# Second attention with scores from three products of rounded parts, shared values turned after their projection, and rotation halves swapped by transfers

## The edit

Four things are done, all in the mixing stage of the second block.

1. The scores of both attentions: the queries and keys (`qb`, `kb`, `qa`, `ka`) are kept as high and low parts in fp32r, and each score product is three fp32r matmuls instead of one in fp32, in an order that alternates between the two heads. ACT makes the high parts and DVE the low ones.
2. `vb` is projected as the other slabs are (weights stationary, 512 tokens moving), copied out by ACT, and turned by four transposes on TensorE.
3. The five permutation products are gone. For `kb` and each slab of `qb`, SyncE issues four SBUF-to-SBUF transfers that write the swapped halves into `swapped`, and DVE reads them from there.
4. The constant `turn_m` and several semaphores of their own are gone; the steps that used them use a shared one. The load of `vp` waits for the last swap.

```diff
+            def swap_halves(n):
+                sp.wait_ge(roped, 1 + 2 * n)
+                src = qb[:, n - 1, :] if n else kb[:, :]
+                for r in range(0, P, DH // 2):
+                    to = r + DH // 2 if r % DH == 0 else r - DH // 2
+                    sp.dma_start(swapped[to:to + DH // 2, :], src[r:r + DH // 2, :]).then_inc(swap_landed, 16)
             for c in range(4):
                 free(S_QB + c)
...
+                if c >= 2:
+                    swap_halves(c - 2)
             for j in range(16):
...
                 load(S_MIX2 + j, w2[:, :, at:at + P])
+                if j < 3:
+                    swap_halves(j + 2)

@@ TensorE
-            s = S_PROJ2 + 4
-            await_slab(s)
-            b = take("vb")
+            whole("vb", S_PROJ2 + 4)
+            whole("kb", S_PROJ2 + 5)
+            wait_emptied(pe, "vb")
+            b = take("vb_turned")
             for i in range(TT):
-                for k in range(KD):
-                    w = tile(s, k)
-                    last = three(psum[:, b, P * i:P * i + P], h_hi[:, k, P * i:P * i + P], h_lo[:, k, P * i:P * i + P],
-                                 *w, k == 0, k == KD - 1)
...
-            whole("kb", S_PROJ2 + 5)
+                last = pe.transpose(psum[:, b, P * i:P * i + P], vb_cols[:, P * i:P * i + P], ident[:, :])
+            last.then_inc(filled[b], 1)
             for c in range(4):
                 whole(("qb", c), S_QB + c)
-                if c == 0:
-                    rope_turn("kb_turn", kb[:, :], 1)
-                else:
-                    rope_turn(("qb_turn", c - 1), qb[:, c - 1, :], 1 + 2 * c)
...
                         if windowed:
-                            pe.wait_ge(roped, 4 + 2 * c)
+                            pe.wait_ge(turned_ready, 2 + c)
                         else:
-                            wait_emptied(pe, ("slab", S_MIX2 + 2 * c))
-                            wait_emptied(pe, ("slab", S_MIX2 + 2 * c + 1))
+                            pe.wait_ge(near_ready, 2 * c + 2)
...
-                        pe.matmul(psum[:, b, 0:width2(t)], q_, k_, start=True, stop=True).then_inc(filled[b], 1)
+                    for n, (q_, k_) in enumerate(((q_hi, k_hi), (q_hi, k_lo), (q_lo, k_hi))):
+                        for j in range(2):
...
+                            last = pe.matmul(psum[:, b, 0:width2(t)], q_[r:r + DH, c, P * i:P * i + P], keys,
+                                             start=n == 0, stop=n == 2)
...
@@ ScalarE
-            for i in range(TT):
-                last = act.activation(vb[:, i, :], psum[:, b, P * i:P * i + P], ACT.Identity, scale=rcol[:, 4 + i:5 + i])
...
+            act.activation(vb_cols[:, :], psum[:, b, :], ACT.Copy).then_inc(emptied[b], 1)
+            def turned_to_high(n):
+                act.wait_ge(roped, 2 + 2 * n)
+                act.activation(qb_hi[:, n - 1, :] if n else kb_hi[:, :], z_t, ACT.Identity).then_inc(turned_high, 1)
+            split_high(S_QB)
+            split_high(S_QB + 1)
+            keep_vb()
+            for c in range(4):
+                if c:
+                    split_high(S_QB + c + 1)
+                turned_to_high(c)
             for t in range(UN2 + 3):
+                if t >= 2 and t % 2 == 0 and t // 2 <= 8:
+                    j = t // 2 - 1
+                    wait_emptied(act, ("slab", S_MIX2 + j))
+                    act.activation((qa_hi, ka_hi)[j % 2][:, j // 2, :], z_m, ACT.Identity).then_inc(near_high, 1)
...
@@ VectorE
-            def embed(name, dst):
-                b = wait_filled(dve, name)
-                dve.tensor_tensor(z_t, psum[:, b, :], sin_sb[:, :], ALU.mult).then_inc(emptied[b], 1)
+            def embed(n, dst):
+                dve.wait_ge(swap_landed, 16 * 4 * (n + 1))
+                dve.tensor_tensor(z_t, swapped[:, :], sin_sb[:, :], ALU.mult).then_inc(dve_step, 1)
...
                 done(dve.tensor_tensor(z_c, dst, cos_sb[:, :], ALU.mult))
...
+                dve.tensor_tensor(z_t, z_t, z_c, ALU.add).then_inc(roped, 1)
+            def turned_low(n):
+                dve.wait_ge(turned_high, n + 1)
+                low_, high_ = (qb_lo[:, n - 1, :], qb_hi[:, n - 1, :]) if n else (kb_lo[:, :], kb_hi[:, :])
+                dve.tensor_tensor(low_, z_t, high_.bitcast(F32), ALU.subtract).then_inc(turned_ready, 1)
...
             for c in range(4):
                 split_low(S_QB + c + 1)
...
+                embed(c, qb[:, c - 1, :] if c else kb[:, :])
                 b = wait_filled(dve, ("qb", c))
                 dve.scalar_tensor_tensor(out=qb[:, c, :], in0=psum[:, b, :], scalar=-float(DH) ** -0.5, in1=rs[:, :],
                                          op0=ALU.mult, op1=ALU.mult).then_inc(roped, 1)
...
+                turned_low(c)
...
+                if t >= 2 and t % 2 == 0 and t // 2 <= 8:
+                    j = t // 2 - 1
+                    dve.wait_ge(near_high, j + 1)
+                    dve.tensor_tensor((qa_lo, ka_lo)[j % 2][:, j // 2, :], z_m, (qa_hi, ka_hi)[j % 2][:, j // 2, :].bitcast(F32),
+                                      ALU.subtract).then_inc(near_ready, 1)
                 if t == 4:
-                    embed(("qb_turn", 3), qb[:, 3, :])
+                    embed(4, qb[:, 3, :])
+                if t == 5:
+                    turned_low(4)
```

More of the change, by code:

```diff
@@ L87, in constants @@
     f = p % DH
-    turn = np.zeros((P, P), np.float32)
-    turn[p, np.where(f < DH // 2, p + DH // 2, p - DH // 2)] = 1.0
-    out["k_turn"] = turn
     out["k_dist"] = np.abs(p[:, None] - np.arange(2 * T - P)[None, :] + T - P).astype(np.float32)
@@ L173, in program @@
         ident = place("ident", [P, P])
-        turn_m = place("turn_m", [P, P])
         rows = place("rows", [P, P])
@@ L248, in program @@
         count_sb = count_0[:, :], rs_fin[:, :]
-        z_t, z_c, rs_q = sq[:, 0, 0, :], sq[:, 0, 1, :], sq[:, 1, 0, :]
+        z_t, z_c, rs_q, z_m = sq[:, 0, 0, :], sq[:, 0, 1, :], sq[:, 1, 0, :], sq[:, 1, 1, :]
         (cos_sb, sin_sb, band, near_mask, stat2, yb_lo, kb), BIG2 = region(OVER, END, [
@@ L256, in program @@
         size4 = 4 * T * BYTES
-        (qa, ka, vp, vb, qb, near, rel, wt2, za, p2), _ = region(BIG2, END, [
-            ("qa", [P, 4, T], F32), ("ka", [P, 4, T], F32), ("vp", [P, 7, T], F32), ("vb", [P, TT, P], F32),
+        (_, _, vp, vb, qb, near, rel, wt2, za, p2), _ = region(BIG2, END, [
+            ("qa_room", [P, 4, T], F32), ("ka_room", [P, 4, T], F32), ("vp", [P, 7, T], F32), ("vb", [P, TT, P], F32),
             ("qb", [P, 4, T], F32), ("near", [P, 2, 2, 3, ROWS * 2 * COLS], F32), ("rel", [P, 2, ROWS * SPAN], F32),
@@ L262, in program @@
         ZA_AT = NEAR_AT + (2 * 2 * 3 * ROWS * 2 * COLS + 2 * ROWS * SPAN + 2 * 10 * P) * BYTES
+        YB_LO_AT = OVER + (2 * T + 3 * P + 3 * 2 * COLS + 2 * 16) * BYTES
+        kb_hi = place("kb_hi", [P, T], F32R, YB_LO_AT + size4)
+        kb_lo = place("kb_lo", [P, T], F32R, OVER - T * BYTES)
+        qb_hi = place("qb_hi", [P, 4, T], F32R, BIG2 + 4 * size4)
+        qb_lo = place("qb_lo", [P, 4, T], F32R, YB_LO_AT)
+        qa_hi = place("qa_hi", [P, 4, T], F32R, BIG2)
+        qa_lo = place("qa_lo", [P, 4, T], F32R, T_AT)
+        ka_hi = place("ka_hi", [P, 4, T], F32R, BIG2 + size4)
+        ka_lo = place("ka_lo", [P, 4, T], F32R, ZA_AT + size4)
+        swapped = place("swapped", [P, T], F32, ZA_AT + 2 * size4 + 2 * 2 * 2 * 3 * P * BYTES // 2)
+        vb_cols = place("vb_cols", [P, T], F32, OVER - 2 * T * BYTES - T * BYTES)
         ya_hi = place("ya_hi", [P, 4, T], F32R, BIG2)
@@ L346, in program @@
         rows_landed, x_landed, const_landed = sem("rows_landed"), sem("x_landed"), sem("const_landed")
-        turn_landed = sem("turn_landed")
+        swap_landed = sem("swap_landed")
         wide_landed = [sem(f"wide_landed{n}") for n in range(4)]
@@ L359, in program @@
         emptied = [sem(f"bank_emptied{b}") for b in range(8)]
-        consts_set, lam_set = sem("consts_set"), sem("lam_set")
+        consts_set = sem("consts_set")
         lam_exp, lam_prod = sem("lam_exp"), sem("lam_prod")
@@ L364, in program @@
         both_summed = sem("both_summed")
-        least_set, expd, ratio_set, combined = sem("least_set"), sem("expd"), sem("ratio_set"), sem("combined")
+        least_set, expd, combined = sem("least_set"), sem("expd"), sem("combined")
         sub_added, sub_root = sem("sub_added"), sem("sub_root")
@@ L384, in program @@
         roped, y2_high = sem("roped"), sem("y2_high")
-        expd2, combined2, near_set, recip2 = sem("expd2"), sem("combined2"), sem("near_set"), sem("recip2")
+        turned_high, turned_ready = sem("turned_high"), sem("turned_ready")
+        near_high, near_ready = sem("near_high"), sem("near_ready")
+        expd2, combined2, near_set = sem("expd2"), sem("combined2"), sem("near_set")
         rel_built, rel_landed, v_stored, vp_landed = sem("rel_built"), sem("rel_landed"), sem("v_stored"), sem("vp_landed")
@@ L388, in program @@
```

(95 more changed lines are left out.)

1 line of the change is left out of this document (removed).

## What the kernel has to compute

```python
def rope(x, pos):
    half = x.shape[-1] // 2
    inv = ROPE_THETA ** (-jnp.arange(half, dtype=jnp.float32) / half)
    ang = pos.astype(jnp.float32)[:, None] * inv[None, :]
    cos = jnp.cos(ang)[None, :, None, :]
    sin = jnp.sin(ang)[None, :, None, :]
    x1 = x[..., :half].astype(jnp.float32)
    x2 = x[..., half:].astype(jnp.float32)
    return jnp.concatenate([x1 * cos - x2 * sin, x2 * cos + x1 * sin], axis=-1)

# second_block, mixing stage
        u = rms_norm(h, mix_norm[l])
        z = u @ w_in[l]
        qa, ka, va, qb, kb, vb, ga, gb = jnp.split(z, SPLITS, axis=-1)
        ...
        ya = neighbourhood_attention_2d(qa, ka, va, na_rpb[l])   # s = q.k * scale + bias; softmax; p @ v
        qb = rope(qb.reshape(B, T, NB_HEADS, HEAD_DIM), pos)
        kb = rope(kb.reshape(B, T, NB_KV_HEADS, HEAD_DIM), pos)
        vb = vb.reshape(B, T, NB_KV_HEADS, HEAD_DIM)
        yb = windowed_gqa_sink(qb, kb, vb, sink_logit[l])        # s = q.k * scale in a window; softmax with sink; p @ v
        merged = jax.nn.sigmoid(ga) * (ya @ w_branch_a[l]) + jax.nn.sigmoid(gb) * (yb @ w_branch_b[l])
        h = h + merged @ w_out[l]
```

## Baseline

| what | value |
|---|---|
| median of 3 runs | 1677.61 us (1674.9 to 1683.42) |
| the profiled execution, its span | 1672.7 us |
| PE busy | 1644.9 us (98%) |
| PEld busy | 1430.5 us (86%) |
| DVE busy | 1109.2 us (66%) |
| ACT busy | 774.6 us (46%) |
| POOL busy | 191.9 us (11%) |
| granted TensorE clock | 9 tenths or more in all 40 slices |

### Profiler output for the unedited kernel

How to read it: one execution, slowest core, us unless ns; L and a number is a source line. 1 busy time by engine, 2 the same in 40 slices (tenths; PEclk the granted TensorE clock), 3 DMA queues, 4 the chain that set the end, 5 groups by cost and what they waited for, 6 DMA issues and landing times.

```text
span 1672.7 us, 26096 instructions
## 1 busy us (share of the span) xinstructions
PE 1644.9 (98%) x10241; PEld 1430.5 (86%) x10241; DVE 1109.2 (66%) x1666; ACT 774.6 (46%) x1292; POOL 191.9 (11%) x193
## 2 busy tenths in 40 slices
PE   7999999999999999999999999999999999999998
PEld 5777687888989989989899887777887899998997
DVE  4888766456757677767768526765455777586773
ACT  3565644223525575525345423554543554253553
POOL 0110210011022011010110231011000200101102
PEclk9999999999999999999999999999999999999999
DMA  9733137356388578464764155222236865537721
GB/s 333 240 131 127 38 99 225 106 159 168 97 218 209 146 164 196 135 143 124 209 159 115 38 145 110 64 60 65 76 100 184 211 159 142 150 80 199 178 87 51
DMA packets 287645, 235.79 MB, mean 141 GB/s; under 512 B 16523, under 2 KB 272455, under 8 KB 287511
## 3 DMA queue, kind: packets, MB, share of 16 engines
q1 hardware_dynamic: 250416, 185.10, 35.3%
q0 software_dynamic: 36752, 48.95, 16.4%
q10 hardware_dynamic: 360, 0.13, 0.0%
HBM read 226.28 MB, written 6.36 MB: 139 GB/s over the span
## 4 chain that ended last, share of the span: by engine, by line
PE 56%; DVE 2%; ACT 1%; DMA 1%; issue 1%; DVEq 0%; ACTq 0%
PE psum L730 10%; PE psum L731 10%; PE psum L732 10%; PE psum L1079 8%; PE psum L1082 8%; PE psum L1081 8%; PE psum L1229 1%; PE psum L1194 1%; PE psum L1249 1%; DMA w_raw<-in_w_out 1%; ACT ring_hi L1682 0%; DVE ring_lo L2271 0%; DVE w_lo L2031 0%; DVE part_raw L2279 0%; PE psum L1167 0%
## 5 line engine op out<-in xcount | busy, mean ns | idle before, releaser
L2271 DVE TENSOR_TENSOR ring_lo<-part_raw,ring_hi 128x1024 fp32r<-128x1024 f32 (+1 forms) x291 | 349.0, 1200 | 166.2 <-ACT ring_hi L1682 165.2
L1682 ACT ACTIVATE ring_hi<-part_raw 128x1024 fp32r<-128x1024 f32 (+1 forms) x291 | 300.5, 1038 | 312.4 <-PE psum L732 211.7
L1079 PE MATMUL psum<-h_hi,ring_hi 128*128 128x256 f32 x928 | 262.9, 283 | 1.8 <-ACT sq L1803 1.8
L1082 PE MATMUL psum<-h_hi,ring_lo 128*128 128x256 f32 x928 | 262.6, 283 | 0.0
L1081 PE MATMUL psum<-h_lo,ring_hi 128*128 128x256 f32 x928 | 262.6, 283 | 0.0
L730 PE MATMUL psum<-hid_hi,ring_hi 128*128 128x512 f32 (+1 forms) x536 | 207.3, 387 | 0.5 <-DVE x_res L2546 0.5
L731 PE MATMUL psum<-hid_lo,ring_hi 128*128 128x512 f32 (+1 forms) x536 | 206.9, 386 | 0.0
L732 PE MATMUL psum<-hid_hi,ring_lo 128*128 128x512 f32 (+1 forms) x536 | 206.8, 386 | 0.0
L1079 PE MATMUL psum<-n_hi,ring_hi 128*128 128x256 f32 x696 | 197.6, 284 | 3.1 <-DVE n_lo L2514 2.4
L1081 PE MATMUL psum<-n_lo,ring_hi 128*128 128x256 f32 x696 | 196.9, 283 | 0.0
L1082 PE MATMUL psum<-n_hi,ring_lo 128*128 128x256 f32 x696 | 196.9, 283 | 0.0
(11 more groups left out here) (332 smaller groups left out, 2828.4 us busy)
## 6 DMA issues: line engine op xcount, KB each, us to landing
part_raw<-in_ffn_w_up SPq DMA_DIRECT2D x66, 512.0 KB, 4.9
part_raw<-in_w_gate_up SPq DMA_DIRECT2D x51, 512.0 KB, 5.4
w_raw<-in_w_in SPq DMA_DIRECT2D x50, 512.0 KB, 3.7
part_raw<-in_ffn_w_gate SPq DMA_DIRECT2D x44, 512.0 KB, 6.3
part_raw<-in_ffn_w_down SPq DMA_DIRECT2D x32, 512.0 KB, 4.9
part_raw<-in_ffn_w_gate POOLq DMA_DIRECT2D x22, 512.0 KB, 7.6
part_raw<-in_ffn_w_up POOLq DMA_DIRECT2D x22, 512.0 KB, 9.8
sq<-in_w_ada SPq DMA_DIRECT2D x20, 512.0 KB, 4.8
```

The costliest lines, as they stand in the source:

```text
L1079: pe.matmul(o, a_hi, b_hi, start=fresh, stop=False, skip_group_check=True)
L1082: last = pe.matmul(o, a_lo, b_hi, start=False, stop=True, skip_group_check=True)
L1682: act.activation(ring_hi[slot][:, 0:n], pool_raw[s_][b][:, 0:n], ACT.Identity).then_inc(f_high, 1)
L2271: dve.tensor_tensor(ring_lo[slot][:, 0:n], raw_[:, 0:n], ring_hi[slot][:, 0:n].bitcast(F32), ALU.subtract).then_inc(f_ready, 1)
```

## Measured

Change in run time: -0.63%.

The median of seven runs each went from 1677.61 to 1670.18 us, 7.4 us or 0.44% less. The measured ratio is 0.9937 (95% interval 0.9921 to 0.9953). It is not the quotient of the two medians, which is 0.9956, and where the difference comes from stays open. In a later series the same kernel took 1665.33 us (four runs) beside 1674.37 us of the kernel before (seven), 9.0 us less, with a ratio of 0.9947 (0.9930 to 0.9964). Both times lie in the forecast range of 1654 to 1675 us, the first nearer to its upper end, and the gain is half to two thirds of the 14.6 us forecast. The profiled execution has a span of 1668.3 us.

The account below looks back on a forecast made before the run. TensorE was taken to bound the kernel, busy for all of 30 us in the middle of the windowed units. Savings of 19 us against 5 us of new waits gave 1663 us expected, between 1654 and 1675 us.

Parts of the forecast that it names:

- the projection of `vb`: On TensorE, 24 products of 512 columns and four transposes replace the 96 products of `vb`: 4.5 us saved.
- the permutation products: Five swap products leave TensorE, each taking 0.96 us to the next start: some 4.5 us saved.
- the scores: Six shorter overlapping products: about 0.45 us for 256 keys, 0.6 for 384; nearly 10 us saved over 32 units.
- new waits: Rotation loop about 6.5 us a slab against 5.5 on TensorE, which waits for the first unit's exponents: 5 us added.
- The strongest way to lose: Transfers queue behind slab loads at five swaps, six score products run singly; waits of 20 us leave 1688 us.

## Looking back

### Why the prediction was right in direction and too large

The forecast took away 4.5 us for the projection of `vb`, 4.5 us for the permutation products and nearly 10 us for the scores, and added 5 us of new waits, for a time of 1663 us. The measured gain was 7.4 and 9.0 us in two series, against 14.6 us forecast. That both times fell inside the forecast range owes something to its width of 21 us, since its largest term was nearly four times too large.

**The main cause of the gain**: TensorE, busy for 98% of the time before and after, has fewer columns to go through in the second block's projections. It reaches the first attention unit 8.4 us sooner (45.0 in place of 53.4 us). Of these, 4.8 us are the projection of the shared values as a weight-stationary slab: with this part alone the stage took 48.6 us, and the whole 1671.59 us beside 1674.5. The other 3.5 us are four of the five permutation products: with the transfers alone the stage took 49.9 us. The forecast had 4.5 us for the projection and 4.5 us for all five permutation products. The four give 0.9 us each, the fifth comes later, and both terms held.

**The step that failed: nearly 10 us from the scores.** The forecast gave a unit 0.45 us for 256 keys and 0.6 for 384. That is what three widths take, 0.35 and 0.52 us at the 0.23 us between slab products of 512 columns, and the delay of 0.1 us behind the unit. It leaves nothing for the fixed part that the old unit had. The runs show full overlap of the two heads in both forms. Between units of 256 and of 384 keys, 128 columns more cost 0.21 us before and 0.17 us after. A slab product takes 0.058 us for 128 columns (a quarter of 0.23), so these are close to four widths and to three, and two heads together take the time of one. So only one width in four goes, and the rest of the old unit's 0.73 us, some 0.31 us, is fixed and stays. The rows of before gave this already: 0.31 us and three widths make 0.66 and 0.83 us. Measured, a unit of 256 keys went from 0.73 to 0.66 us, and one of 384 from 0.95 to 0.83. Over 24 and 8 units that makes 2.6 us by the starts, of which 1.9 us is seen in the two long stretches of units; with the scores alone the kernel took 1673.38 us beside 1674.5, a ratio of 0.9992 (0.9983 to 1.0002). Issuing all products of one head before those of the other left a unit of 384 keys at the same 0.72 us from its first start to the slab product behind it.

A part of what is fixed stands behind the unit. The first product of a slab behind it holds the next for 0.34 in place of 0.23 us, in both kernels. The Trainium skill, TensorEngine Tiling (Array Packing), Key Properties, says that changing the tiling mode drains the engine. A unit works on 64 rows and the slab behind it on 128, so this would apply here, but these 0.11 us don't show it: a slab product that follows a wait, with no other mode in between, holds the next for 0.34 us too. This is the kernel before, in its stage of `w_out`:

```profile
1290.99 0.50 PE L730 MATMUL psum<-m_hi,w_hi 128*128 128x512 f32 x1 [1.94 <-DVE w_lo L2031]
1291.33 0.39 PE L731 MATMUL psum<-m_lo,w_hi 128*128 128x512 f32 x1
1291.56 0.40 PE L732 MATMUL psum<-m_hi,w_lo 128*128 128x512 f32 x1
```

What the fixed part of a unit consists of stays open.

**The 5 us of new waits.** The forecast had VectorE's last scaling fall behind TensorE, which then waits for the first unit's exponents. The mechanism was right. A rotation is a loop of VectorE's scaling, four issues on SyncE of 0.5 to 0.6 us, 2.0 us to landing, and three more passes of VectorE, 6.55 us in all, against 5.5 us on TensorE for a slab. After four slabs VectorE is behind, and TensorE waits 2.05 us for the first scaled exponents. What I had not foreseen is the clock: behind that wait TensorE ran for 3.4 us at a granted clock of 0.51. At that clock its products start 0.43 us apart in place of 0.23, so this costs some 1.7 us. That the four transfers in line are needed for this is shown by taking them away: with one transfer of 256 KB for each rotation (which leaves out the swap, but no bytes and no pass) the wait and the slow stretch were gone, the stretch from the first unit to the first weighing took 22.1 us in place of 26.1, and the whole kernel 1662.31 us in place of 1665.33. From the first issue to the landing four transfers took 3.9 us, and one of 256 KB 2.2 to 3.1 us.

The 26 passes added on VectorE and ScalarE do not cause the wait by themselves, but they aren't free. With the scores and these passes alone, and no transfers, TensorE waited 0.17 us for the first exponents, and the same stretch became 0.8 us longer, though the six units in it became 0.6 us shorter. With the transfers alone and none of these passes the wait was 1.55 us, and the clock stayed at its full level. So the wait of 2.05 us is the two together; how much of it each adds was not taken apart further.

On the 2.0 us to landing: the Trainium skill, DMA: Bandwidth & Descriptors, Anatomy of one DMA, gives a fixed cost of about 2.0 us for transfers that GpSimd issues. Here transfers of 64 KB issued by SyncE took 1.9 to 2.3 us in the changed kernel, so the trace agrees for this queue too.

**The strongest way to lose** had transfers queueing behind slab loads of 512 KB, and six score products one after the other at 0.7 us or more a unit, for 1688 us. The first did not come: no transfer of the changed kernel took longer than 2.3 us. The second did not come either, since the products ran in pairs; that the units still average 0.70 us is their fixed part.

**The sum.** With the terms as measured it is 4.8 and 4.4 us for the products (3.5 for four, 0.9 for the fifth) and 2.5 us for the scores (1.9, and 0.6 in the first units). The stretch of the first units should so have gone from 23.3 to 21.8 us and took 26.2, which gives back 4.4 us, near the 5 forecast. That leaves 7.3 us. From the root of the norm to the end of the branches the first profile of the changed kernel is 7.4 us ahead, and the medians are 7.4 and 9.0 us.

What stays open: the three parts alone add to 5.9 us by their medians, and together they gave 9.0 us. Each part's interval reaches some 1.6 us either way. Up to the end of the branches the parts' profiles add to 6.7 us against 7.4, so most of the gap seems to lie behind the changed stage. There the stage of `w_out` varied by 6 us from profile to profile, and the start of the last FFN ran for some 3.4 us at half the granted clock in the profiles of all three parts and not in that of the kernel before, which costs 1.7 us each time.

### What to carry to other kernels

Before giving a gain to smaller products, take two sizes of the old product: their difference gives the cost per column, and what is left of either is fixed and stays. One duration alone can't tell a fixed part from half an overlap. When a step leaves the busiest engine for a transfer, write the new loop out with each issue, the landing and the passes, and hold it against what the busy engine does in the meantime: four small transfers cost 0.8 to 1.7 us more a turn than one large one here, and that decided whether the engine waited for 2 us. Such a wait on TensorE cost nearly twice its length here, when the clock fell behind it.

### What the runs showed of the hardware

- Products of two heads on different halves of the array's rows start in pairs even where the program has three of one head first: the pairs start at 1071.75, 1072.03 and 1072.20 us, and a unit of 384 keys takes 0.72 us in either order. The Trainium skill, TensorE: Matmul & The Clock Gate, in What overlaps and what doesn't, says that matmuls start and end strictly in program order. These records differ from that, and the measurement decides here; that the starts of the records are those of the array, and that the engine was given the products in the kernel's order, is taken from the trace and the kernel's text alone.
- Two heads on 64 rows each overlap fully: 128 columns more cost a unit 0.21 us with plain fp32 and 0.17 us with three fp32r products, and a slab product takes 0.058 us for 128 columns.
- Behind waits of TensorE of 2.0 and 2.1 us for the first exponents the granted clock fell to its lower level (1.2 GHz) for 3.4 us in all three profiles of kernels with that wait, and behind one of 1.55 us it stayed at the full level. At the start of the last FFN, where all eight kernels wait, it fell behind 1.46, 1.81 and three times about 2.0 us, and stayed at the full level behind 1.46, 2.01 and 2.35 us. The length of the wait alone doesn't decide.
- An issue on SyncE of a transfer of 32 partitions and 64 KB took 0.5 to 0.6 us, one of 128 partitions and 256 KB 0.47 to 0.56 us. Between these two the number of transfers counts, and not their size.
- Of the eight loads of 512 KB of `w_out` the fourth took 7.9 to 14.2 us to land and the fifth 12.7 to 14.9 us over the eight profiles, the others 3.3 to 6.7 us. TensorE waited 6.0 us behind the longest landing of the fourth, and 2.7 and 3.1 us behind those of 10.9 and 11.4 us.
